# One channel tile's depthwise convolution carried out in the layer-norm stage of a streaming encoder layer, with orders and loads of the feed-forward stage moved

**Trace summary.** How to read it: one execution, slowest core, us unless ns; L and a number is a source line. 1 busy time by engine, 2 the same in 40 slices (tenths; PEclk the granted TensorE clock), 3 DMA queues, 4 the chain that set the end, 5 groups by cost and what they waited for, 6 DMA issues and landing times. The chain is left out here.

```text
span 1632.2 us, 26098 instructions
## 1 busy us (share of the span) xinstructions
PE 1575.7 (97%) x10338; PEld 1456.4 (89%) x10338; DVE 1168.7 (72%) x1418; ACT 673.3 (41%) x1459; POOL 98.9 (6%) x78
## 2 busy tenths in 40 slices
PE   6999999999999999999999999999999998999997
PEld 6998888887988999999988999999999997788886
DVE  5579889799798225355549998888888886464555
ACT  5546446446445234311125333333333333353443
POOL 0000000000000113333221000000000000000000
PEclk9999999999999999999999999999999999999999
DMA  6330320400422522632333122222222224856563
GB/s 192 87 85 1 96 81 20 132 27 25 122 69 86 192 81 72 241 109 86 97 118 111 40 74 65 73 68 80 80 80 80 80 84 154 287 192 225 176 216 133
DMA packets 176813, 176.21 MB, mean 108 GB/s; under 512 B 13019, under 2 KB 144831, under 8 KB 176696
## 3 DMA queue, kind: packets, MB, share of 16 engines
q1 hardware_dynamic: 176696, 174.60, 33.8%
HBM read 135.35 MB, written 39.21 MB: 107 GB/s over the span
## 5 line engine op out<-in xcount | busy, mean ns | idle before, releaser
L2417 PE MATMUL bank<-whi,gk 128*128 128x512 f32 x748 | 236.2, 391 | 2.7 <-DVE gk L2260 2.4
L2395 PE MATMUL bank<-ops_T,whi 128*128 128x256 f32 (+1 forms) x1216 | 230.2, 288 | 1.5 <-ACT snap L2060 1.5
L2395 PEld LDWEIGHTS bank<-ops_T,whi 128*128 128x128 f32 x1216 | 190.0, 188 | 1.7 <-issue 1.7
L2395 PE MATMUL bank<-ops_T,wlo 128*128 128x256 f32 (+1 forms) x608 | 174.0, 286 | 0.0
L2395 PE MATMUL bank<-ops_B,whi 128*128 128x288 f32 (+1 forms) x912 | 172.8, 288 | 0.0
L2417 PEld LDWEIGHTS bank<-whi,gk 128*128 128x128 f32 x748 | 140.4, 188 | 35.0 <-DVE gk L2260 5.2
L846 DVE SCALAR_TENSOR_TENSOR c_sb<-u,dww,c_sb 128x1118 f32<-128x1118 f32 x120 | 165.7, 1381 | 2.6
L2256 DVE TENSOR_TENSOR wlo<-wraw,whi 128x1024 fp32r<-128x1024 f32 x66 | 80.8, 1224 | 116.0 <-ACT whi L2100 116.0
L2417 PE MATMUL bank<-wlo,gk 128*128 128x512 f32 x396 | 154.3, 390 | 0.0
L2395 PEld LDWEIGHTS bank<-ops_B,whi 128*128 128x128 f32 x912 | 142.5, 188 | 0.0
L2395 PE MATMUL bank<-ops_B,wlo 128*128 128x256 f32 x456 | 130.5, 286 | 0.0
(11 more groups left out here) (261 smaller groups left out, 3657.5 us busy)
## 6 DMA issues: line engine op xcount, KB each, us to landing
wraw<-in_w_down SPq DMA_DIRECT2D x132, 256.0 KB, 3.0
wraw<-in_w_in SPq DMA_DIRECT2D x30, 512.0 KB, 4.9
wraw<-in_w_up SPq DMA_DIRECT2D x44, 256.0 KB, 4.1
wraw_odd<-in_w_up SPq DMA_DIRECT2D x44, 256.0 KB, 3.9
scr_g<-cvv SPq DMA_DIRECT2D x22, 512.0 KB, 2.7
graw<-scr_g SPq DMA_DIRECT2D x44, 192.0 KB, 3.5
scr_gate<-gst SPq DMA_DIRECT2D x11, 544.0 KB, 4.3
gch<-scr_gate SPq DMA_DIRECT2D x16, 368.0 KB, 3.7
```

What stands on the lines that cost most here:

```text
L2395: mm = pe.matmul(psum[:, 2 * r + chunk, 0:c1_ - c0], wt[:, ws], y[:, part, k, c0:c1_], start=(first and k == 0 and n == 0), stop=(k == 3 a ...
L2417: mm = pe.matmul(out[:, :], y, w[:, s, cols], start=(k == 0 and x == 0), stop=(k == NF - 1 and x == len(passes) - 1))
```

**Starting point.**

| quantity | value |
|---|---|
| time, median of 3 | 1633.7 us (1631.02 to 1637.44) |
| the profiled execution's own time | 1633.97 us |
| span of the profiled execution | 1632.2 us |
| TensorE busy | 1575.7 us (97%) |
| VectorE busy | 1168.7 us (72%) |
| ScalarE busy | 673.3 us (41%) |
| bytes moved, mean rate | 176.21 MB, 108 GB/s |
| mean granted TensorE clock | 0.994 |

**Task.**

```python
proj = rmsnorm(x, norm1_g) @ w_in + b_in
q, k, v, glu_a, glu_b, g_attn, g_conv = split(proj)           # 3 x 512, 2 x 512, 2 x 1024 columns
a = stick_breaking_attention(q, k, v) @ w_attn_out            # 8 heads x 64
u = glu_a * sigmoid(glu_b)                                    # 512 channels
c = causal_dwconv(u, dw_w, dw_b)                              # 31 taps per channel
c = silu(layernorm(c, cn_g, cn_b)) @ w_conv_out + b_conv_out  # norm over the 512 channels
x = x + (sigmoid(g_attn) * a + sigmoid(g_conv) * c) @ w_out
up = causal_dwconv(rmsnorm(x, norm2_g) @ w_up, ffn_dw_w, ffn_dw_b)   # 2 x 2816 columns, 3 taps
gate, val = split(up)
x = x + (silu(gate) * val) @ w_down                           # then a final rmsnorm
```

**Patch.** In attention, the fourth channel tile's 31 taps leave `TAPS`. The other three tiles' 93 taps are dealt over the four windows (23, 23, 23 and 24), so that some taps of a tile are carried into the next window. The fourth tile is convolved at the start of the layer-norm stage, straight into the layer norm's input tile; its store to HBM and its reload go away, and the layer norm's steps move from the gate products 4 to 30 to the gate products 15 to 30. `u` and `c_sb` live on until the layer-norm stage ends.

In the second norm, the fourth full product of the first up pair runs at the end of that stage instead of in the feed-forward stage. In the up products, the splits of the second half of the weights go ahead of the preceding pair's last evacuation, tails, convolution and gating; each block product runs its two column chunks under the same weight, instead of one chunk after the other. In the down product, the first sweep's loads of steps 7 to 13 are no longer queued behind the last gated store and the tail rows, the last pair's convolution and gating run between later steps, and the reloads of the residual go from steps 8 to 16 to steps 14 to 22.

```diff
--- before.py
+++ after.py
@@ -115,6 +115,8 @@
         hlo = sb("hlo", [P, KT, T], F32R, hctx)
+        u = sb("u", [P, 2, UCOLS], c=hctx)
+        c_sb = sb("c_sb", [P, COUT], c=hctx)
         w_in = a["w_in"][0].rearrange("(k p) n -> p k n", p=P)
@@ -484,8 +486,6 @@
             o_sb = sb("o_sb", [P, T], c=c2)
-            u = sb("u", [P, 2, UCOLS], c=c2)
-            c_sb = sb("c_sb", [P, COUT], c=c2)
             sigb = sb("sigb", [P, 368], c=c2)
@@ -515,7 +515,7 @@
                     taps += [(p, k) for k in range(sum(own[p]))]
-                    assert sum(own[p]) + (sum(carried[p + 1]) if p < PAIRS - 1 else 0) == CW
+                    assert p == PAIRS - 1 or sum(own[p]) + sum(carried[p + 1]) == CW
                     for r in range(NR):
@@ -523,13 +523,13 @@
             TAPS = dealt([[0, 0, 0, 0, 0, 0, 0, 0, 0, 0, 0, 0, 0, 0, 0, 0, 0],
-                          [0, 0, 0, 0, 0, 0, 0, 0, 0, 0, 0, 0, 0, 0, 0, 0, 0],
-                          [0, 0, 0, 0, 0, 0, 0, 0, 0, 0, 0, 0, 0, 0, 0, 0, 0],
-                          [0, 0, 0, 0, 0, 0, 0, 0, 0, 0, 0, 0, 0, 0, 0, 0, 0]],
-                         [[3, 2, 1, 1, 3, 2, 2, 2, 3, 2, 0, 0, 0, 0, 1, 3, 6],
-                          [0, 3, 3, 1, 3, 3, 2, 2, 2, 2, 1, 0, 0, 0, 1, 3, 5],
-                          [0, 3, 3, 2, 3, 2, 3, 2, 2, 2, 0, 0, 0, 0, 1, 3, 5],
-                          [0, 3, 3, 3, 3, 3, 2, 2, 3, 1, 3, 3, 2, 0, 0, 0, 0]])
+                          [0, 3, 3, 1, 1, 0, 0, 0, 0, 0, 0, 0, 0, 0, 0, 0, 0],
+                          [0, 3, 3, 1, 2, 2, 2, 2, 1, 0, 0, 0, 0, 0, 0, 0, 0],
+                          [0, 3, 3, 2, 2, 2, 2, 2, 2, 1, 2, 2, 1, 0, 0, 0, 0]],
+                         [[3, 2, 1, 1, 2, 1, 1, 1, 2, 1, 0, 0, 0, 0, 1, 3, 4],
+                          [0, 0, 0, 0, 0, 0, 2, 2, 2, 1, 1, 0, 0, 0, 1, 3, 3],
+                          [0, 0, 0, 0, 0, 0, 0, 0, 0, 0, 1, 0, 0, 0, 1, 2, 3],
+                          [0, 0, 0, 0, 0, 0, 0, 0, 0, 0, 0, 0, 0, 0, 0, 0, 0]])
             gst2 = stage[:, :, :].rearrange("p t n -> p (t n)")[:, 0:3 * T].rearrange("p (r t) -> p r t", r=3)
@@ -582,11 +582,11 @@
                         load_past(p, j, "k")
-                    if p:
-                        store_c(p - 1)
                     for j in range(2):
...
                     for s in range(3):
+                        if p and s == 2:
+                            store_c(p - 1)
                         if p < PAIRS - 2:
@@ -602,12 +602,13 @@
                         load_past(3, j, "k")
-                    store_c(2)
                     for j in range(2):
...
                             load_past(3, 3, "k")
+                        if g == 4:
+                            store_c(2)
                         load_slot(sp, g, 5, gate_col(5 + g))
@@ -616,7 +617,6 @@
                         sp.dma_start(scr["gate"][g], gst2[:, g % 3, :]).then_inc(gate_out2, 16)
-                    store_c(3)
                     store_o(3)
@@ -1207,6 +1207,7 @@
             csd_done, crs_done, cn_done, csig_done = sem("csd_done"), sem("crs_done"), sem("cn_done"), sem("csig_done")
+            tap3_done = sem("tap3_done")
             caff_done, cact_done, chi_done, clo_done = sem("caff_done"), sem("cact_done"), sem("chi_done"), sem("clo_done")
@@ -1217,9 +1218,9 @@
                 sp.dma_start(scr["gate"][4], gst2[:, 1, :]).then_inc(gate_out2, 16)
-                sp.wait_ge(c_out, 32 * PAIRS)
+                sp.wait_ge(c_out, 32 * (PAIRS - 1))
                 sp.wait_ge(o_out, 16 * PAIRS)
-                for m in range(4):
+                for m in range(PAIRS - 1):
                     sp.dma_start(craw[:, m, :], scr["c"][m]).then_inc(c_in, 16)
@@ -1314,14 +1315,14 @@
                         act.activation(ctail[:, CC * x:CC * x + CC], bank[7][0:CW - 1, :], ACT.Copy).then_inc(tail_done, 1)
-                    if j in (7, 9, 11):
-                        squares((j - 7) // 2)
-                    if j == 15:
+                    if j in (16, 17, 18):
+                        squares(j - 16)
+                    if j == 19:
                         roots()
-                    if j in (18, 22, 26):
-                        sigmoids((j - 18) // 4)
-                    if j in (21, 25, 29):
-                        c_hi((j - 21) // 4)
+                    if j in (22, 24, 26):
+                        sigmoids((j - 22) // 2)
+                    if j in (25, 27, 29):
+                        c_hi((j - 25) // 2)
                     if j % 3 == 2 and j // 3 < len(PREP3) - 4:
@@ -1340,7 +1341,29 @@
 
-                dve.wait_ge(c_in, 64)
+                def tap(k):
+                    p = PAIRS - 1
+                    w = dww[:, p, k:k + 1]
+                    x = u[:, p % 2, k:k + COUT]
+                    if k == 0:
+                        dve.wait_ge(c_out, 32 * p)
+                        dve.tensor_scalar(c_sb[:, :], x, w, prm[:, PRM_DWB + p:PRM_DWB + p + 1], ALU.mult, ALU.add
+                                          ).then_inc(tap3_done, 1)
+                        return
+                    dve.wait_ge(tap3_done, k)
+                    if k < CW - 1:
+                        dve.scalar_tensor_tensor(out=c_sb[:, :], in0=x, scalar=w, in1=c_sb[:, :], op0=ALU.mult,
+                                                 op1=ALU.add).then_inc(tap3_done, 1)
+                        return
+                    dve.scalar_tensor_tensor(out=craw[:, p, 0:SEQ], in0=x[:, 0:SEQ], scalar=w, in1=c_sb[:, 0:SEQ],
+                                             op0=ALU.mult, op1=ALU.add).then_inc(tap3_done, 1)
+                    dve.scalar_tensor_tensor(out=craw[:, p, SEQ:T], in0=x[:, U_SAMPLE:COUT], scalar=w,
+                                             in1=c_sb[:, U_SAMPLE:COUT], op0=ALU.mult, op1=ALU.add).then_inc(tap3_done, 1)
+
+                for k in range(CW):
+                    tap(k)
+                dve.wait_ge(tap3_done, CW + 1)
+                dve.wait_ge(c_in, 16 * (PAIRS - 1))
                 for c, (c0, c1_) in enumerate(CHUNKS):
@@ -1397,7 +1420,7 @@
                     gate_job(j)
-                    if j == 4:
+                    if j == 15:
                         pe.wait_ge(ones_done, 1)
@@ -1409,8 +1432,8 @@
                         mm.then_inc(tail_ready, 1)
-                    if j in (8, 10, 12):
-                        c = (j - 8) // 2
+                    if j in (17, 18, 19):
+                        c = j - 17
                         channel_mean(c, csq[:, 0, 0:CHUNKS[c][1] - CHUNKS[c][0]], sqsum_done).then_inc(var_ready, 1)
@@ -1831,10 +1854,11 @@
 
-                dve.wait_ge(s5["gain_in"], 16)
                 for d in (4, 5):
...
                 for pos, t in enumerate(ORDER):
+                    if pos == 0:
+                        dve.wait_ge(s5["gain_in"], 16)
                     dve.wait_ge(s5["sd5_done"], pos + 1)
@@ -1879,6 +1903,10 @@
                     mm.then_inc(s5["xt5_ready"], 1)
+                pe.wait_ge(lo_w, 2)
+                pe.wait_ge(dn4_ev, 18 * LAST + 18)
+                full_product(pe, 0, 3, 0)
+                full_product(pe, 0, 3, 1).then_inc(pr_done, 1)
 
@@ -1999,18 +2027,20 @@
                         load_step(2)
-                for n in range(3, 7):
+                for n in range(3, 11):
                     load_step(n)
                 store_g(NF - 1)
+                for n in range(11, 14):
+                    load_step(n)
                 sp.wait_ge(ft_done, 1)
...
                                      frow[:, 2 * x + r, :]).then_inc(y_out, 16)
-                for n in range(7, NS):
+                for n in range(14, NS):
                     load_step(n)
-                    if n - 8 in range(NT):
-                        load_back(n - 8)
+                    if n - 14 in range(NT):
+                        load_back(n - 14)
                     if n % NF == 8 and n > NF:
@@ -2028,7 +2058,7 @@
                     if i < FIRST7:
-                        act.wait_ge(pr_done, products_before(i - 1) + 2 + 2 * n)
+                        act.wait_ge(pr_done, products_before(i - 1) + (2 + 2 * n if i > 1 else 3 + n))
                     elif i == FIRST7:
@@ -2039,7 +2069,7 @@
                     x, h = (0, 0, 1, 1)[q], (0, 1, 1, 0)[q]
-                    act.wait_ge(pr_done, products_before(i) + q + 1)
+                    act.wait_ge(pr_done, products_before(i) + q + 1 if i else (1, 3, 4, 2)[q])
                     if i:
@@ -2114,9 +2144,9 @@
                     if i:
+                        weights_hi(i, 1)
                         full_evac(i - 1, 3)
                         tails(i - 1)
-                        weights_hi(i, 1)
                         token_hi(i)
@@ -2149,23 +2179,27 @@
                         step_hi(0)
+                    snapshot(i, 2)
+                    if i == NF - 1:
                         step_hi(1)
-                    snapshot(i, 2)
                     if i + 1 < NF:
...
                 step_hi(2)
+                step_hi(3)
```

(47 more changed lines are left out.)

**Forecast.** The prediction took TensorE to bound nearly the whole span, with VectorE close behind in attention. Its terms, 11 us in attention, 4 in the second norm and 3 in the down product, sum to 18 us less: 1615 us, range 1596 to 1630.

**After the run.** The kernel now needs 0.68% less time.

The changed kernel takes 1622.34 us (median; 1621.4 to 1624.95) where the kernel before takes 1633.7 us: a ratio of 0.9932, 95% interval 0.9915 to 0.9949, 11.4 us less. The 0.7% are the sum of larger steps in both directions.

The account below looks back on a forecast made before the run.

Parts of the forecast that it names:

- Attention loses 11 us: Attention: with 43 us of taps leaving VectorE, TensorE's idle time shrinks, about 11 us less.
- The layer-norm stage stays as it is: Layer-norm stage: taps end long before the 16th gate product, the normalisation's last steps stand where they stood, no change.
- the strongest way to the slower side: TensorE waits at the mean products or the mixing stage's start, while attention, bound by TensorE, gives nothing: 1645 us.
- The second norm gains 4 us: Second norm: the moved full product fills the end wait, the earlier weight split keeps the next pair from eating it, 4 us less.
- The down product gains 3 us: Down product: loading ahead of the last store and moving the residual's reloads saves about 3 of 5 us lost to loads.
- The swapped chunk order gives nothing: Block products of the up products: the swapped chunk order has the same matmuls and was given no gain.

**Why the prediction was right in its direction and its sum too large.**

The forecast was 18 us less, 1615 us; 11.4 us were measured, inside the range. The signs of three terms were right, and a fourth, forecast as nothing, was a loss of 7 us. The three came to 19.9 us in the trace instead of 18 (9.3 in attention, 5.1 from the first `w_out` product to the last block product, 5.5 in the down product). That the time stayed in the range is owed to its width: the loss was not foreseen in the sum.

- **Main cause of the measured outcome.** The gain is mostly waits of TensorE taken away behind the mixing stage, since what the convolution's move won in attention was lost again right behind it. With only the second norm's and the feed-forward stage's edits the kernel took 1625.37 us instead of 1635.06 (0.9935), within the intervals as much as the whole change gives (0.9932). With only the convolution's edits it took 1631.27 us (0.9975): TensorE began the gate products 8.2 us earlier, and of these 1.6 us were left at the first `w_out` product. Of the edits behind the mixing stage, the wait for the second norm's gain moved alone gave 1631.8 us instead of 1634.39 (0.9974), and the down product's orders alone 1629.51 us (0.9975). The moved full product and the earlier splits were not run alone; in the three traces that have them, the time from the last `w_out` product to the last block product is 1.3 to 1.6 us shorter.
- **"Attention loses 11 us."** Right in direction and nearly in size: 445.4 us became 436.1 us. VectorE lost 43 us of taps, but TensorE sets the pace there, so only TensorE's own waits could be won. VectorE's waits for sigmoids grew from 14.4 to 41.2 us and for GLU products from 4.6 to 15.3 us. The forecast spread the gain over four windows; 7.0 of the 9.3 us came from one stall each near the start of the second and the third window. Two things in it were missed. A tile's first tap also waited for the preceding tile's store (6.3 us in total): with a second buffer for the sum and all taps left in place, one of the two stalls went and attention took 442.2 us, a third of the gain. And the wait of TensorE of 2.3 us was followed by nearly 4 us of matmuls at half their rate.
- **"The layer-norm stage stays as it is."** This step failed, and it is why the sum was too high. The forecast reasoned that the normalisation's last steps stand behind the same gate products as before. That holds for the last of ScalarE's three high parts; the first two moved from the gate products 21 and 25 to 25 and 27, and the second began at 652.20 us instead of 644.52. Behind it lies a chain through GpSimd and the DMA queues: GpSimd's low parts, in turn with weight splits that ScalarE's copies feed, and the reload of the attention output, which may start only when the low parts are done. In the kernel before, the last low part was done at 663.9 us, with TensorE in gate products until 670 us. After the change TensorE was through at 661.5 us and the last low part was done at 662.6 us, hardly earlier. TensorE idled 3.8 us at the stage's change, which waited for GpSimd's last weight split behind that low part (done at 664.9 us), and 1.7 us for the low part of the attention output, and ran at a granted clock of 0.65 and 0.67 from 665 to 675 us. With the normalisation's steps put earlier and the last low part taken out from behind a weight split, the time from the first gate product to the first `w_out` product went back from 167.1 to 160.0 us, and the kernel took 1614.4 us, 0.9867 of the time before. The sentence in the prediction on the strongest way to the slower side named this wait, but only together with an attention that gains nothing.
- **"The second norm gains 4 us: the moved full product fills the wait at the stage's end, and the earlier split keeps the next pair from eating this again."** The size was about right, the causes only in part. The wait at the stage's end was there and went from 2.40 to 0.32 us. But 3.7 us up to the last `w_out` product (3.4 with this wait moved alone) came from VectorE's wait for the loaded gain, which the forecast did not name and which stood ahead of two additions that don't need it: TensorE stopped for 2.0 us and then ran slowly until 852.6 us. The idle time of a window of 94 us was read as one wait; it was three (1.2, 2.0 and 2.0 us). The earlier splits did not do what was forecast: TensorE's wait for a split in the full products was 1.9 us before and 2.2 after. Up to the last full product 3.2 us were won, part of it because in the kernel before TensorE ran at a granted clock of 0.76 behind that wait (918 to 924 us) and in the kernel after at 1.00; 1.8 us were lost again in the block products, where TensorE now waits 2.3 us for a copy by ScalarE. In the two other kernels with these edits, where the clock fell behind that wait again (0.77 and 0.72 over 6 us), the numbers are 1.7 and 0.1, and 1.6 and 0.3 us.
- **"The down product gains 3 us."** Right in mechanism, too small: 5.5 us in the whole change, 4.9 us with these orders alone. The forecast had found 5 us lost between 1360 and 1429 us and kept 2 of them as lost, because the residual's reloads would still meet the steps' loads. They cost next to nothing: in the first 72 us of the down product TensorE ran 318 matmuls instead of 295, and 72 us at the forecast's 0.2266 us each are 318.
- **"The swapped chunk order gives nothing."** Nothing in the runs speaks against it, and none shows it alone: from the last full to the last block product it took 402.5 us in the kernel before and 402.6 us with all edits behind the mixing stage and none ahead of it.

**What to carry to other kernels.**

When an engine that isn't the bottleneck is relieved, the gain is the bottleneck's waits and no more; count those, and then ask of the next stage what was hidden behind the time that goes away. Here a chain whose last low part was done some 6 us before TensorE left the stage became the thing that TensorE waited for, and it gave back most of the gain until it was moved too. A wait placed ahead of operations that don't need it, or a store that the next user of a single buffer waits for, is cheap to find in the list of waits and was worth about as much here as moving 43 us of work (0.9974 and 0.9966 of the time against 0.9975).

**What was not expected of the hardware.**

A short wait of TensorE can cost more than its length. After the wait of 2.31 us near 222 us the matmuls ran 0.32 us apart instead of 0.17 us until 228 us, the lower of the clock's two levels (1.2 instead of 2.4 GHz); the granted clock of that stretch of 6 us was 0.72. Not every wait did it: in the kernel after, TensorE was busy only 3.76 of the 6 us from 906 us on, and the granted clock of that stretch and of those after it stayed at 1.00. At the same place in the program the kernel before ran at 0.76 behind such a wait. Kernel before, then kernel after:

```profile
222.00:228.00 6.00, 3.69 (x14) 3.59 (x13) 5.89 (x8) 1.06 (x8) 0.00 (x0) 0.72 0.00 0
...
918.00:924.00 6.00, 6.00 (x39) 6.00 (x39) 5.86 (x4) 0.00 (x0) 0.00 (x0) 0.76 0.62 174
```

```profile
906.00:912.00 6.00, 3.76 (x31) 3.53 (x30) 3.87 (x4) 5.37 (x9) 0.00 (x0) 1.00 0.00 0
912.00:918.00 6.00, 6.00 (x50) 6.00 (x50) 5.97 (x5) 2.42 (x6) 0.00 (x0) 1.00 0.27 98
```

What decides between the two was not tested.

The same tap is slower beside GpSimd. In attention, where GpSimd is idle, it takes 1381 ns; in the layer-norm stage the mean of 29 was 1662 ns and the longest took 3411 ns. The group by line and two windows of the kernel after, without and with a weight split on GpSimd:

```profile
L1355 DVE SCALAR_TENSOR_TENSOR c_sb<-u,dww,c_sb 128x1118 f32<-128x1118 f32 x29 | 48.2, 1662 | 1.0
```

```profile
536.00:541.00 5.00, 5.00 (x33) 5.00 (x32) 4.86 (x5) 1.63 (x3) 0.00 (x0) 1.00 0.86 235
...
563.00:569.00 6.00, 6.00 (x38) 6.00 (x37) 5.93 (x3) 2.03 (x3) 3.51 (x1) 1.00 0.00 0
```

The first has 5 VectorE instructions in 5 us, the second 3 in 6 us, with 3.51 us of GpSimd. The Trainium skill, "GPSIMD Engine Reference", section Specifications, says that GpSimd's interfaces to SBUF are shared with VectorE and contended by VectorE instructions with two SBUF inputs, which the tap is; the trace agrees. It did no harm here, since the taps ended at 580 us and the first mean product stood at 590 us.
